# Expert blocks: the low part of the turned x made by POOL in SBUF instead of by correction products on TensorE

### What does this kernel compute?

```python
M = T * TOP_K_IN_GROUP                      # 2048 * 2 rows
padded = ((counts + MOE_BLOCK - 1) // MOE_BLOCK) * MOE_BLOCK   # blocks of 128 rows, one expert each
...
def expert_block(args):
    xb, e = args                            # xb: 128 x 1024
    a = xb @ w_gate[e]                      # 1024 x 512
    u = xb @ w_up[e]                        # 1024 x 512
    return (jax.nn.silu(a) * u) @ w_down[e] # 512 x 1024
```

### What was edited?

The correction products and the negated identity that they used are gone. ScalarE copies each half of the turned x out twice, once rounded to float32r (high part) and once in float32 (xT, a new tile of 128 x 1024), and POOL subtracts the one from the other in SBUF, half by half. TensorE waits for the first half of the low part ahead of the gate product and for the second half at its fifth step. The turning of the next x now waits for ScalarE's copies of this one. POOL's order in an iteration is now: pick the indices of the next gather and of the scatter, multiply, gather, subtract twice, scatter.

```diff
--- before.py
+++ after.py
@@ -1606,7 +1606,7 @@
         hid = p.sb("hid", [P, F])
         hidT = p.sb("hidT", [P, FT, P])
         y = p.sb("y", [P, D])
-        minus = p.sb("minus_ident", [P, P], F32R)
+        xT = p.sb("xT_full", [P, KT, P])
         w_hi = {n: p.sb(f"{n}_hi", [P, PIECE], F32R) for n in SPLIT}
         w_lo = {n: p.sb(f"{n}_lo", [P, PIECE], F32R) for n in SPLIT}
         xtp = [p.ps(f"ext{i}", [P, BANK]) for i in range(2)]
@@ -1614,7 +1614,7 @@
         up = p.ps("up", [P, F])
         hp = p.ps("hp", [P, F])
         yp = [p.ps(f"yp{i}", [P, BANK]) for i in range(2)]
-        names = ("hold ids_ready rows_ready gathered x_turned x_hi x_rest x_lo minus_made gate_product up_product gate_activated "
+        names = ("hold ids_ready rows_ready gathered x_turned x_hi x_copied x_lo gate_product up_product gate_activated "
                  "up_copied hidden hidden_turned hidden_copied down_half down_product y_copied y_stored").split()
         s = {n: p.sem("e_" + n) for n in names}
         s_hi = {n: p.sem(f"e_{n}_hi") for n in SPLIT}
@@ -1650,14 +1650,27 @@
 
             @block.gpsimd
             def _(pool):
+                def pick_ids(g):
+                    if not isinstance(g, int) or g:
+
+                        pool.wait_ge(s["gathered"], 16 * g)
+                    pool.tensor_copy(ids[:, :], t.ids[:, bass.ds(g, 1)]).then_inc(s["ids_ready"], 1)
+
                 def fetch(g):
-
+                    pool.wait_ge(s["ids_ready"], g + 1)
                     pool.wait_ge(s["x_turned"], 2 * g)
-                    pool.tensor_copy(ids[:, :], t.ids[:, bass.ds(g, 1)]).then_inc(s["ids_ready"], 1)
-                    pool.wait_ge(s["ids_ready"], g + 1)
                     pool.sem_inc(s["hold"], 1)
                     pool.indirect_dma_start(out=xg[:, :], out_offset=None, in_=t.h2,
                                             in_offset=bass.IndirectOffsetOnAxis(ap=ids[:, 0:1], axis=0)).then_inc(s["gathered"], 16)
+
+                def x_rest(g):
+
+                    for h in range(2):
+                        pool.wait_ge(s["x_hi"], 2 * g + h + 1)
+                        pool.wait_ge(s["x_copied"], 2 * g + h + 1)
+                        cols = slice(h * TPB, (h + 1) * TPB)
+                        pool.tensor_tensor(xT_lo[:, cols, :].rearrange("p b n -> p (b n)"), xT[:, cols, :].rearrange("p b n -> p (b n)"),
+                                           xT_hi[:, cols, :].rearrange("p b n -> p (b n)").bitcast(F32), ALU.subtract).then_inc(s["x_lo"], 1)
 
                 def multiply(g):
                     pool.wait_ge(s["gate_activated"], g + 1)
@@ -1665,26 +1678,37 @@
                     pool.wait_ge(s["hidden_turned"], g)
                     pool.tensor_tensor(hid[:, :], gate[:, :], up_sb[:, :], ALU.mult).then_inc(s["hidden"], 1)
 
-                def send(g):
+                def pick_rows(g):
 
                     pool.wait_ge(s["y_stored"], 16 * g)
                     pool.tensor_copy(rows[:, :], t.rows[:, bass.ds(g, 1)]).then_inc(s["rows_ready"], 1)
+
+                def send(g):
                     pool.wait_ge(s["rows_ready"], g + 1)
                     pool.wait_ge(s["y_copied"], 2 * g + 2)
                     pool.sem_inc(s["hold"], 1)
                     pool.indirect_dma_start(out=t.y, out_offset=bass.IndirectOffsetOnAxis(ap=rows[:, 0:1], axis=0),
                                             in_=y[:, :], in_offset=None).then_inc(s["y_stored"], 16)
 
-                fetch(0)
-                fetch(1)
+                for g in range(2):
+                    pick_ids(g)
+                    fetch(g)
+                x_rest(0)
+                pick_ids(2)
                 multiply(0)
                 fetch(2)
+                x_rest(1)
                 total = total_blocks(pool)
                 with pool.Fori(1, total) as g:
+                    pick_ids(g + 2)
+                    pick_rows(g - 1)
                     multiply(g)
                     fetch(g + 2)
+                    x_rest(g + 1)
                     send(g - 1)
-                send(last_block(pool))
+                end = last_block(pool)
+                pick_rows(end)
+                send(end)
                 pool.wait_ge(s["gathered"], total * 16 + 32)
                 pool.wait_ge(s["y_stored"], total * 16)
                 pool.sem_inc(s["hold"], 1)
@@ -1694,31 +1718,27 @@
             def _(pe):
                 def turn(g):
                     pe.wait_ge(s["gathered"], 16 * g + 16)
-                    pe.wait_ge(s["x_lo"], 2 * g)
+                    pe.wait_ge(s["x_copied"], 2 * g)
                     for h in range(2):
                         for j in range(TPB):
 
-                            mm = pe.matmul(xtp[h][:, j * P:(j + 1) * P], xg[:, h * TPB + j::KT], t.ident, start=(j == 0), stop=(j == TPB - 1),
-                                           is_transpose=True)
+                            mm = pe.transpose(xtp[h][:, j * P:(j + 1) * P], xg[:, h * TPB + j::KT], t.ident)
                         mm.then_inc(s["x_turned"], 1)
-
-                def x_rest(g):
-                    for h in range(2):
-                        pe.wait_ge(s["x_hi"], 2 * g + h + 1)
-                        pe.matmul(xtp[h][:, :], minus[:, :], xT_hi[:, h * TPB:(h + 1) * TPB, :].rearrange("p b n -> p (b n)"),
-                                  start=False, stop=True, skip_group_check=True).then_inc(s["x_rest"], 1)
 
                 def ready_for(g):
                     return [pe.value_load(t.ready[0:1, c, bass.ds(g, 1)], min_val=1, max_val=CHUNKS * (EXPERTS + 1))
                             for c in range(CHUNKS)]
 
-                def products(bank, name, xs, cols, lo, n, ready):
+                def products(bank, name, xs, cols, lo, n, ready, halves=None):
 
                     steps = PIECE // cols
                     hi, lo_ = w_hi[name], w_lo[name]
                     for k in range(steps):
                         if ready is not None and k % (steps // CHUNKS) == 0:
                             pe.wait_ge(s_split[name], ready[k // (steps // CHUNKS)])
+                        if halves is not None and k == TPB:
+
+                            pe.wait_ge(s["x_lo"], halves)
                         at = slice(k * cols + lo, k * cols + lo + n)
                         pe.matmul(bank[:, :], xs[0][:, k, :], hi[:, at], start=(k == 0), stop=False)
                         pe.matmul(bank[:, :], xs[0][:, k, :], lo_[:, at], start=False, stop=False)
@@ -1726,9 +1746,9 @@
                     return mm
 
                 def gate_product(g, ready):
-                    pe.wait_ge(s["x_lo"], 2 * g + 2)
+                    pe.wait_ge(s["x_lo"], 2 * g + 1)
                     pe.wait_ge(s["gate_activated"], g)
-                    products(gp, "w_gate", (xT_hi, xT_lo), F, 0, F, ready).then_inc(s["gate_product"], 1)
+                    products(gp, "w_gate", (xT_hi, xT_lo), F, 0, F, ready, halves=2 * g + 2).then_inc(s["gate_product"], 1)
 
                 def up_product(g, ready):
                     pe.wait_ge(s["up_copied"], g)
@@ -1757,14 +1777,11 @@
                     else:
                         mm.then_inc(s["down_half"], 1)
 
-                pe.wait_ge(s["minus_made"], 1)
                 turn(0)
-                x_rest(0)
                 ready = ready_for(0)
                 gate_product(0, ready)
                 up_product(0, ready)
                 turn(1)
-                x_rest(1)
                 total = total_blocks(pe)
                 with pe.Fori(1, total) as g:
                     ready = ready_for(g)
@@ -1774,7 +1791,6 @@
                     up_product(g, ready)
                     turn(g + 1)
                     down_product(g - 1, 0, loads)
-                    x_rest(g + 1)
                     down_product(g - 1, 1, loads)
                 end = last_block(pe)
                 loads = down_ready(end)
@@ -1793,9 +1809,8 @@
                         act.wait_ge(s["x_turned"], 2 * g + h + 1)
                         act.wait_ge(s["up_product"], g)
                         act.activation(wide(xT_hi, h), xtp[h][:, :], ACT.Copy).then_inc(s["x_hi"], 1)
-                    for h in range(2):
-                        act.wait_ge(s["x_rest"], 2 * g + h + 1)
-                        act.activation(wide(xT_lo, h), xtp[h][:, :], ACT.Copy).then_inc(s["x_lo"], 1)
+                        act.wait_ge(s["x_lo"], 2 * g)
+                        act.activation(wide(xT, h), xtp[h][:, :], ACT.Copy).then_inc(s["x_copied"], 1)
 
                 def activate(g):
                     act.wait_ge(s["gate_product"], g + 1)
@@ -1820,7 +1835,6 @@
                         act.wait_ge(s["down_product" if h else "down_half"], g + 1)
                         act.activation(y[:, h * BANK:(h + 1) * BANK], yp[h][:, :], ACT.Copy).then_inc(s["y_copied"], 1)
 
-                act.activation(minus[:, :], t.ident, ACT.Copy, scale=-1.0).then_inc(s["minus_made"], 1)
                 split_x(0)
```

### What does the profiler show before the change?

How to read it: one execution, slowest core, us unless ns; L and a number is a source line. 1 busy time by engine, 2 the same in 40 slices (tenths; PEclk the granted TensorE clock), 3 DMA queues, 4 the chain that set the end, 5 groups by cost and what they waited for, 6 DMA issues and landing times. The chain is left out here.

```text
span 3056.0 us, 43871 instructions
## 1 busy us (share of the span) xinstructions
PE 2734.4 (89%) x14368; PEld 2158.6 (71%) x14370; DVE 1630.6 (53%) x3084; ACT 1031.6 (34%) x1888; POOL 424.5 (14%) x367
## 2 busy tenths in 40 slices
PE   6899999995998899999997799589999999999960
PEld 2677788884777778988987688466676667677730
DVE  2622334422887877666674455666553664531507
ACT  4411211111666655444444343122222222222224
POOL 0111111100000000000000000023342333332310
PEclk8899999997999999999998899689999999999985
DMA  6122245535332233232202444358867787864648
GB/s 226 58 94 89 90 138 177 193 113 158 97 98 76 78 89 88 73 84 89 81 11 63 145 141 147 118 219 309 327 208 285 292 302 258 326 213 162 210 178 362
DMA packets 129647, 494.06 MB, mean 162 GB/s; under 512 B 16820, under 2 KB 41476, under 8 KB 115920
## 3 DMA queue, kind: packets, MB, share of 16 engines
q1 hardware_dynamic: 101912, 386.56, 37.2%
q0 software_dynamic: 25680, 98.79, 9.2%
q10 hardware_dynamic: 1896, 6.70, 0.6%
HBM read 391.76 MB, written 100.24 MB: 161 GB/s over the span
## 5 line engine op out<-in xcount | busy, mean ns | idle before, releaser
L1754 PE MATMUL ex_yp<-ex_w_down_raw,ex_hidT 128*128 128x512 f32 x752 | 338.1, 593 | 1.3 <-ACT ex_hidT L1809 1.3
L437 PE MATMUL prj_acc<-h_hi,prj_w_hi 128*128 128x512 f32 x800 | 331.2, 414 | 7.8 <-DVE prj_w_lo L654 7.6
L437 PE MATMUL prj_acc<-h_hi,prj_w_lo 128*128 128x512 f32 x800 | 313.5, 392 | 0.0
L1849 DVE CAST ex_w_gate_hi<-ex_w_gate_raw 128x2048 fp32r<-128x2048 f32 x64 | 80.9, 1264 | 435.6 <-PE ex_gp L1725 336.2
L437 PE MATMUL prj_acc<-h_lo,prj_w_hi 128*128 128x512 f32 x800 | 313.0, 391 | 0.0
L978 PEld LDWEIGHTS fox_value<-unit_v,fox_probT 128*128 128x128 f32 x2176 | 271.1, 192 | 17.2 <-ACT fox_probT L1008 6.8
L978 PE MATMUL fox_value<-unit_v,fox_probT 128*128 128x64 f32 x2176 | 276.3, 271 | 3.8 <-ACT fox_probT L1008 3.3
L1754 PEld LDWEIGHTS ex_yp<-ex_w_down_raw,ex_hidT 128*128 128x128 f32 x752 | 139.2, 190 | 141.1 <-issue 136.7
L998 ACT ACTIVATE fox_prob<-fox_prob,fox_low 128x128 f32<-128x128 f32 (+15 forms) x128 | 153.6, 1200 | 114.5 <-DVE fox_low L1043 114.0
L944 PE MATMUL diff_score<-unit_k_both,unit_q_hi 128*128 128x512 f32 (+2 forms) x320 | 146.5, 458 | 42.8 <-DMA unit_v<-v_d 34.1
L437 PEld LDWEIGHTS prj_acc<-h_hi,prj_w_hi 128*128 128x128 f32 x800 | 151.0, 189 | 45.7 <-issue 8.3
(11 more groups left out here) (290 smaller groups left out, 5549.0 us busy)
## 6 DMA issues: line engine op xcount, KB each, us to landing
ex_w_gate_raw<-in_w_gate SPq DMA_DIRECT2D x32, 2048.0 KB, 9.4
ex_w_up_raw<-in_w_up SPq DMA_DIRECT2D x32, 2048.0 KB, 11.0
ex_w_down_raw<-in_w_down SPq DMA_DIRECT2D x32, 2048.0 KB, 10.1
w_raw<-in_w_in POOLq DMA_DIRECT2D x24, 512.0 KB, 4.7
unit_q_hi<-q_hi_d SPq DMA_DIRECT2D x32, 384.0 KB, 5.1
unit_q_lo<-q_lo_d SPq DMA_DIRECT2D x32, 384.0 KB, 5.2
mod_xs<-in_w_ada SPq DMA_DIRECT2D x8, 1024.0 KB, 6.5
q_hi_d<-prj_hi SPq DMA_DIRECT2D x32, 256.0 KB, 2.2
```

The source lines that it names most:

```text
L437: mm = pe.matmul(bank, a_[:, k, :], b_[:, k, rhs_cols], start=(k == 0 and a_ is w_hi[w] and b_ is h_hi), stop=(k == KT - 1 and a_ is w_lo[w]))
L1754: mm = pe.matmul(yp[half][:, :], hidT[:, k, :], t.raw["w_down"][:, at], start=(k == 0), stop=(k == FT - 1))
L1849: dve.tensor_copy(w_hi[name][:, at], t.raw[name][:, at]).then_inc(s_hi[name], 1)
```

### How long did it take before?

| | before |
|---|---|
| time of the profiled execution / its span | 3057.92 us / 3056.0 us |
| mean granted TensorE clock | 0.947 |
| busy share of the span: PE, DVE, ACT, POOL | 89%, 53%, 34%, 14% |
| expert stage, 2150 to 2350 us: PE, DVE, ACT, POOL busy | 197.23, 101.69, 49.02, 62.83 us of 200 |
| same stretch: granted clock, DMA busy share, GB/s | 1.00, 0.78, 291 |
| 2150 to 2900 us: gathers by POOL (L1659) | x38, 71.3 us, mean 1877 ns |
| 2150 to 2900 us: scatters by POOL (L1675) | x37, 38.6 us, mean 1044 ns |
| whole span: gate products of high parts (L1723 ex_gp) | x376, eight in each block |

### Did it help?

The edit cost 0.74% of the run time.

The kernel became slower: 3081.21 us median (3080.71 to 3082.38) against 3059.53 us, a ratio of 1.0074 with a 95% interval of 1.0062 to 1.0086. The profiled execution after has a span of 3078.8 us, 22.8 us more than before.

What follows compares the result with a forecast made beforehand. The prediction took TensorE to set the time in the expert stage. 22 us gained, less 8 to 10 us for stalls (6 to 10) and start and end (about 2), left some 13 us: 3047 us, range 3035 to 3060.

Steps and rivals of the forecast that it cites:

- What was removed: Expert stage, TensorE: dropping two correction products per block saves 0.48 us a block, 22 us over 47 blocks.
- The timing of the subtractions: POOL, behind multiplication and gather: two subtractions of 1.26 to 2.1 us each end in time, 1 us spare for the first.
- leave POOL's busy stretch: POOL's order in a block: the two index copies no longer stand in its busy stretch; no size given.
- granted in full: TensorE's clock in the expert stage: fully granted, so a matmul taken out is time taken out unless a new wait replaces it.
- The quarrel of POOL and DVE: Blocks where the expert changes: split weights delayed 1 to 2 us, stalls of 0.3 to 1.5 us, together 6 to 10 us.
- Start and end: Start and end: the change adds about 2 us there.
- The way to the other side that was named: Most blocks: POOL and DVE delay each other, 0.8 us late each, 38 us lost against 22, 3077 us; slower had chance 0.10.

### Why was the prediction wrong?

The time was forecast at 3047 us (3035 to 3060), faster; it is 3081 us, slower by 0.74%.

**The main cause.** POOL now picks the scatter's indices ahead of the multiplication, and that pick may not overwrite its tile before the scatter of the block before has landed. A scatter takes 11.9 us from issue to landing (median, after), and goes out about 10 us behind the turning of a block that lasts 19 to 24 us. So it lands up to 4 us after the up product has ended, and the multiplication's data are there 0.9 us after that end. 37 of 45 multiplications begin over 0.5 us late, up to 5.1 us: in 26 of these blocks the scatter landed after the data were there, in the other 11 the copy itself stood behind a DVE instruction. The two new subtractions stand behind the multiplication and the gather, and the next gate product waits for the first of them: TensorE lost 31.8 us there in the loop, where the kernel before lost 1.3; 25 of them fall in the 26 blocks with the late landing and 6 in the other 11. The three longest waits, 3.9 us each, are paid a second time: the granted clock, 1.00 until then, is 0.50 for 3.4 to 6.8 us around and behind the end of each, and the matmuls of the gate product start 0.43 us apart instead of 0.23. That costs 7 us, and about 1 us more is lost to the low clock in the loop's first block. With the pick moved back behind the subtractions and nothing else changed, the kernel took 3054.2 us instead of 3081.2, and the clock did not fall in the loop once its first block was done; with only the wait for the scatter put back ahead of the multiplication it took 3079.4.

**What was removed: right.** The two correction products were priced at 0.48 us a block, 22 us in all. The undisturbed block went from 19.62 to 19.15 us, 0.47 us. In a variant with the index pick back in its place and subtractions a quarter as long, 18 us of it arrived at the clock (3040.4 against 3058.7 us).

**The timing of the subtractions: the step that failed.** The prediction laid out one block of the kernel before, let the multiplication begin where it began there, 0.94 us behind the turning, put the gather and two subtractions behind it, and found both halves in time with 1 us to spare for the first. The durations on POOL were fair (1.37 us for a subtraction in the mean, where 1.26 to 2.1 were taken). The start was not: it said that the two index copies "leave POOL's busy stretch" and did not ask what each copy waits for. In the kernel before, the copy for the scatter waited for the same landing, but behind the gather, where POOL had nothing else to do. Moved ahead, it passes its wait on to all that follows. With the new order alone, and the correction products kept, the kernel took 3057.6 us, no change: the order is harmless while only the turning of the hidden tile depends on the multiplication, and while the multiplication starts on time no gate product in the loop waits for the subtractions. Neither the order alone (no change) nor POOL's load alone (two subtractions that nothing reads, 8.0 us) shows the loss of their sum. The forecast also took the clock as "granted in full" and put nothing on its falling; in the changed kernel it is 0.50 for 17 us of the loop, at the three longest waits.

**The quarrel of POOL and DVE: right in kind, somewhat low in size.** Forecast were 6 to 10 us of late weights. Two POOL subtractions added to the kernel before, with nobody reading them, cost 8.0 us; in the changed kernel with the pick moved back, shortening them by three quarters gave 13.8 us. There the block is 0.47 us shorter, so DVE has less room; that this explains the difference is argued, not shown. In the trace the two engines take turns by whole instructions: a POOL copy of 128 numbers that takes 0.18 us alone began while DVE subtracted and ended with it, 2.25 us later, and a DVE subtraction of 2.29 us took 4.76 while POOL did two of 1.25. The Trainium skill, in "SBUF — State Buffer", section "SBUF: two separate sides", says that the port pair which VectorE and GpSimd share is "an exclusive lock, not a bandwidth split", taken for a whole instruction, by DVE also where it has two inputs in SBUF; the trace agrees. The same section says that while DVE runs an operation in a two-port mode GpSimd cannot write a DMA's descriptors; the gather's issue beside DVE took 3.25 us here instead of 1.02 and ended 0.12 us after DVE's cast, which agrees, though the trace does not show in which mode the cast ran, and DVE had been subtracting before it. A DVE subtraction holds an issue up too: 20 of the scatter's issues, with a DVE subtraction alone in flight beside them, took 2.85 us, where 0.99 is usual.

**Start and end: too low.** About 2 us were allowed, with no row read from the start: the rows begin at 2070 us, while the stage begins at 2002.3 us. The gate product of the second block starts 6.2 us later than before (5.8 counted from the stage's first turning), since the first low part waits for POOL's gather issue (3.35 us beside DVE) and then for a subtraction; the end gives back 0.5 us. Three variants that keep this start and change only the loop lose 5.2 to 5.5 us there.

**The way to the other side that was named** gave 3077 us, near the measured time, but that is luck, since it went through a different event: each block late by 0.8 us because of POOL and DVE. Measured, 16 of 45 blocks lost 0.15 us or less and three lost over 4 us each ahead of the gate product; nine blocks were late by 0.7 us in about the way that was named, 6 us together.

### What carries over to other kernels?

When an instruction is moved up in an in-order queue, list every semaphore it waits for, not only its duration: its wait moves with it and is paid by all that stands behind it. A copy of 0.2 us that guards a buffer of a transfer under way is a wait for that transfer; put it last, or give the transfer a second buffer. And judge such a move together with what new work hangs on the end of the queue, because a wait that is free with one consumer costs 25 to 27 us with the next. Look at the granted clock too when a busy TensorE gets a wait of some microseconds: here the half clock after three such waits cost 7 us on top of them.

### What did the runs show that was not expected?

The gather has a deadline of its own: with the subtractions ahead of it, the issue moved from 4.2 to 9.8 us behind the turning (medians), its median landing time in the stretch from 6.8 to 12.1 us, and the kernel took 3160.9 us instead of 3081.2, with TensorE idle 70.5 us for the gathered rows (7.9 of it at the start of the stage, which every variant has).

A wait in the list is smaller than what it costs. In the kernel before, a late chunk of w_gate shows as 0.45 us:

```profile
2168.25 0.39 PE L1725 MATMUL ex_gp<-ex_w_gate_hi,ex_xT_lo 128*128 128x512 f32 x1
2169.09 0.50 PE L1723 MATMUL ex_gp<-ex_w_gate_hi,ex_xT_hi 128*128 128x512 f32 x1 [0.45 <-DVE ex_w_gate_lo L1851]
```

The starts are 0.84 us apart, where the matmuls of this product follow each other at 0.23, so 0.61 us are lost; the idle time is counted from the modelled end of the matmul before. Over the stage the list gave 7.2 us for the weights, the starts give 14.9 us for all the latenesses of the loop, 1.0 us of it a low clock in the first block. The weights were nearer to TensorE's path than the prediction took them to be.
